# A fused hybrid decoder block on eight cores: elementwise steps of the mixer moved from ScalarE to VectorE and GpSimd, and new cost numbers in the list scheduler that orders the program

## The chip, the cores and the metric

The kernel runs on one Trainium2 chip, on 8 cores at once. Each core takes one sequence of the batch and runs the same program; the cores exchange nothing. The metric is device time in microseconds of the slowest core.

## The reference, cut to what matters

One layer on x of shape (8, 4096, 1024). A gated short convolution and a gated linear recurrence (RG-LRU) work side by side on one projection, their outputs are normalized apart and projected back, and an MLP with squared ReLU follows.

```python
h = rmsnorm(x, norm_mix_g)
u = einsum('bsd,dc->bsc', h, w_in)                 # 1024 -> 3584
gate_b, gate_c, v, x_r, g = split(u)               # 512, 512, 512, 1024, 1024
y_conv = gate_b * causal_dwconv(gate_c * v, conv_w)        # 3 taps
xr = causal_dwconv(x_r, rnn_conv_w) + rnn_conv_b           # 4 taps
r = sigmoid(block_diag(xr, w_a) + b_a); i = sigmoid(block_diag(xr, w_x) + b_x)
a = exp(-8 * r * softplus(-lam)); bx = sqrt(1 - a*a) * i * xr
h_t = a_t * h_(t-1) + bx_t                                 # scan over the sequence
y_rnn = h * gelu(g)
x = x + concat[rmsnorm(y_conv), rmsnorm(y_rnn)] @ w_out    # 1536 -> 1024
x = x + relu(rmsnorm(x) @ W1)**2 @ W2                      # 1024 -> 4096 -> 1024
out = rmsnorm(x)
```

## The kernel before, in words

A core's sequence is cut into 8 chunks of 512 positions. A chunk passes two "threads" of the program text. `mix_thread(s)` normalizes chunk s of x, transposes it to `hTa` (TensorE against `s_ident`, ScalarE copies the result out of PSUM), and then makes the 28 tiles of the w_in product, each of 8 matmuls of 128x512 into bank 0 or 1 (`win_tile`). Tiles 0 to 7 pass through gelu into `gl`. Tiles 8 to 15 are the recurrence, one j for each 128 channels, in three stages that rotate over 3 slots of temporaries (`s_t_xh`, `s_t_acc`, `s_t_tr`, `s_t_ti`, `s_t_a`): `stageA` copies the tile out of PSUM to `xh`, runs the 4 taps on VectorE into `acc`, and casts `acc` to bf16 in `xrb`; `stageA2` is two gate matmuls on `xrb` (`s_bda`, `s_bdx`) into banks 2 and 3; `stageB` is ten exponential and logarithm passes on ScalarE and one multiply on GpSimd; `stageC` is multiply, scan, multiply on VectorE, then the square `ysq` (summed by small matmuls against `s_ones`) and the scaled bf16 copy `ybf`. Tiles 16 to 27 are the short convolution, which ends in the same `ysq` and `ybf`. The w_out product (`s_ybf`) is added to the residual tiles `s_x`, whose sums of squares ScalarE takes with an activation into `s_junk`, and a second transpose makes `hTb`. `mlp_thread(s)` then makes 8 blocks of W1 (`hTb`; ScalarE's Relu into `s_rt`, GpSimd's square into `s_z`) and of W2 (`s_z`; VectorE adds each bank to `s_x`), normalizes, stores, and loads chunk s+2 into the same `s_x` buffers.

`drive` writes `mix_thread(s+1)` and `mlp_thread(s)` interleaved, 2 steps to 3. The first mixer has no MLP beside it and the last MLP no mixer. That text is not the order in which the engines work. `GraphSched.schedule` takes all operations with their dependencies, gives each a cost by `op_cost`, plays a list schedule, and writes the instructions of each engine in the order of the starts that it plays. Each engine then runs its own list strictly in that order and waits on semaphores, so costs that are off leave an engine waiting at the head of its list while later work is ready.

Weights come in float32. GpSimd's queue casts them once by DMA to bf16 in a DRAM scratch `ws` (26 blocks of 1 MB; blocks 0 to 6 are w_in, of which 4 to 6 are cast in four pieces each, then w_out and w1, w2), and SyncE's queue loads blocks from `ws` into 6 ring slots, again and again. The same SyncE queue loads x, stores y, and at the start loads the block-diagonal gate weights (`s_gl<-w_a`, `s_gl<-w_x`, two DMAs each) into the first two tiles of `gl`, from where VectorE casts them to `s_bda` and `s_bdx`. The first gelu overwrites that place.

Of the kernel before, what the change touches and what calls it, by code (L numbers as in the profile page):

```python
# [206 lines left out]
class GraphSched:  # L207

    def __init__(self):
        self.ops = []  # L210
# [15 lines left out]
    def schedule(self):  # L226
# [21 lines left out]
        utset = [getattr(ops[u[0]][1], "meta", (0, 0, None))[2] for u in units]  # L248
        lastw, readers = {}, {}
# [36 lines left out]
        WINDOW = 48  # L286
        while done < nu:
            best = None
            for e in ENGINES:
# [4 lines left out]
                for u in lst[:WINDOW]:  # L294
# [95 lines left out]
def build(NCH=NCH_FULL):  # L390
# [16 lines left out]
    with es:  # L407
# [49 lines left out]
        def emit_program(S, dry, order):  # L457
# [160 lines left out]
            def mix_thread(s):  # L618
# [26 lines left out]
                def stageA(j):  # L645
# [4 lines left out]
                    S.op("act", f_act(t["xh"][:, 3:515], banks[bi][:], AF.Copy), reads=[B_bank[bi]], writes=[Bt["xh"]])  # L650
# [7 lines left out]
                    S.op("act", f_act(xrb[sl][:], t["acc"][:, 0:T], AF.Copy), reads=[Bt["acc"]], writes=[B_xrb[sl]])  # L658
# [22 lines left out]
                def stageC(j):  # L681
# [28 lines left out]
                for j in range(4):  # L710
# [12 lines left out]
                    for k in (1, 0):  # L723
# [194 lines left out]
```

How the kernel before makes its waits and increments, by code:

```python
    def emit(self, eng, handle, sems):  # L107
        for waits, fn, signal, dma in self.lists[eng]:
            for owner, cnt in waits:
                mult = 16 if owner in self.dma_sems else 1
                handle.wait_ge(sems[owner], cnt * mult)
            if fn is None:
                continue
            ins = fn(handle)
            if dma is not None:
                ins.then_inc(sems[dma], 16)
            elif signal:
                ins.then_inc(sems[eng], 1)
```

## Time and profile before

| | us |
|---|---|
| median of 3 runs | 1975.63 (1967.82 to 2156.9) |
| profiled execution, its own time | 1968.4 |
| its span, slowest core (core 6) | 1966.9 |
| the other cores' spans | 1931.1 to 1965.7 |
| TensorE busy | 1593.3 (81%) |
| VectorE busy | 1023.1 (52%) |
| ScalarE busy | 950.8 (48%) |
| GpSimd busy | 508.8 (26%) |
| mean granted TensorE clock, core 6 | 0.921 |

The busy times are unions of intervals over the whole span; the stages of a chunk load the engines very differently, so they are to be read by stretch. A stage returns every 220 us or so, once for each chunk.

### The profile page before, as it was taken

The page shows a single profiled execution, that of the slowest core. Times are in us where ns is not written, and L with a number is a line of the kernel's source. Part 1 is how long each engine was busy: PE and PEld are TensorE (multiplying, and loading weights), DVE is VectorE, ACT ScalarE, POOL GpSimd, SP SyncE. Part 2 cuts the span into 40 slices and gives each one's busy share as a digit, 9 for nine tenths or more (in the row PEclk, how much of TensorE's full clock was granted, in tenths as well). Part 3 has the DMA queues.
Part 4 walks back from the last instruction along what each step waited for, and adds up shares of the span by engine and source line. Part 5 has one row for each costly group of instructions (what it writes and reads, how often), then busy time and mean ns, then how long its engine had stood idle before and what let it go on. Part 6 is the DMA issues. An engine that isn't in the chain of part 4 may idle for free.

```text
span 1966.9 us, 28040 instructions; the slowest of 8 cores (1931.1 to 1966.9 us)
## 1 busy us (share of the span) xinstructions
PE 1593.3 (81%) x7680; PEld 721.9 (37%) x7680; DVE 1023.1 (52%) x1367; ACT 950.8 (48%) x1707; POOL 508.8 (26%) x623
## 2 busy tenths in 40 slices
PE   0054679897899959998698959999598969999798
PEld 0021234343343424344343424344243434444343
DVE  0115443776257643676347652676337662586435
ACT  1018543953458343863448433782338534682312
POOL 1313112430225202450124302340114302241131
PEclk9995789999899979999799979999799988999899
DMA  9999999734333353343443453333533363333441
GB/s 175 106 204 146 143 162 200 187 135 162 122 144 126 132 172 137 121 147 129 155 149 128 150 172 109 128 129 135 186 129 129 129 198 111 122 128 137 163 151 64
DMA packets 72774, 282.89 MB, mean 144 GB/s; under 512 B 19504, under 2 KB 31792, under 8 KB 46000
## 3 DMA queue, kind: packets, MB, share of 16 engines
q1 hardware_dynamic: 41856, 253.82, 38.1%
q0 software_dynamic: 30768, 27.27, 13.0%
q8 instruction: 70, 1.15, 0.2%
q14 instruction: 80, 0.66, 0.1%
HBM read 291.55 MB, written 44.04 MB: 171 GB/s over the span
## 4 chain that ended last, share of the span: by engine, by line
PE 59%; issue 11%; DMA 11%; DVE 10%; ACT 8%; SPq 1%; DVEq 0%; ACTq 0%; POOL 0%; POOLq 0%
PE bank L146 57%; DVE s_t_acc L164 4%; DMA s_x<-x 4%; ACT s_t_tr L142 4%; DMA s_gl<-w_a 3%; DMA ws<-w_in 2%; PE bank L150 2%; DVE s_x L164 1%; ACT s_hTb L142 1%; DVE s_t_ti L154 1%; DVE s_t_xh L168 1%; DMA s_ring<-ws 1%; DVE s_t_acc L160 1%; SPq L185 1%; DVE s_x L154 1%
## 5 line engine op out<-in xcount | busy, mean ns | idle before, releaser
L154 DVE TENSOR_TENSOR s_x<-bank,s_x 128x512 f32<-128x512 f32 x512 | 349.5, 685 | 326.3 <-PE bank L146 316.5
L146 PE MATMUL bank<-s_ring,s_z 128*128 128x512 bf16 x2048 | 485.0, 380 | 26.8 <-DVE s_x L154 26.8
L146 PE MATMUL bank<-s_hTb,s_ring 128*128 128x512 bf16 x2048 | 486.4, 394 | 14.3 <-ACT s_hTb L142 10.8
L154 POOL TENSOR_TENSOR s_z<-s_rt 128x512 bf16<-128x512 f32 x256 | 292.0, 1141 | 725.3 <-ACT s_rt L142 703.2
L146 PE MATMUL bank<-s_hTa,s_ring 128*128 128x512 bf16 x1792 | 433.9, 392 | 55.4 <-DMA s_ring<-ws 44.0
L146 PEld LDWEIGHTS bank<-s_hTb,s_ring 128*128 128x128 bf16 x2048 | 203.7, 101 | 277.9 <-issue 60.1
L146 PEld LDWEIGHTS bank<-s_ring,s_z 128*128 128x128 bf16 x2048 | 195.2, 98 | 262.0 <-issue 41.8
L146 PEld LDWEIGHTS bank<-s_hTa,s_ring 128*128 128x128 bf16 x1792 | 176.9, 100 | 277.4 <-issue 87.0
L142 ACT ACTIVATE s_rt<-bank 128x512 f32<-128x512 f32 x256 | 150.2, 592 | 236.0 <-PE bank L146 220.4
L150 PE MATMUL bank<-s_ident,s_hn 128*128 128x128 bf16 x512 | 53.5, 268 | 210.3 <-DVE s_hn L164 119.0
L164 DVE SCALAR_TENSOR_TENSOR s_t_acc<-s_t_xh,s_pv,s_t_acc 128x512 f32<-128x512 f32 x256 | 204.8, 800 | 5.9 <-DVE s_t_acc L164 0.5
L142 ACT ACTIVATE s_junk<-s_x 128x1024 bf16<-128x1024 f32 x96 | 101.1, 1053 | 206.9 <-DVE s_x L164 122.3
L164 DVE SCALAR_TENSOR_TENSOR s_hn<-s_x,s_rs,s_gbc 128x1024 bf16<-128x1024 f32 x64 | 81.1, 1286 | 184.1 <-ACT s_rs L142 110.0
L146 PE MATMUL bank<-s_ring,s_ybf 128*128 128x512 bf16 x768 | 172.1, 381 | 3.1 <-DVE s_t_a L154 2.7
L142 ACT ACTIVATE s_t_tr<-s_t_tr 128x512 f32<-128x512 f32 x256 | 159.6, 627 | 0.0
L150 PEld LDWEIGHTS bank<-s_ident,s_hn 128*128 128x128 bf16 x512 | 42.7, 120 | 227.0 <-issue 220.4
L164 DVE SCALAR_TENSOR_TENSOR s_x<-bank,s_rsAB,s_x 128x512 f32<-128x512 f32 x128 | 95.6, 748 | 43.7 <-PE bank L146 33.1
L146 PEld LDWEIGHTS bank<-s_ring,s_ybf 128*128 128x128 bf16 x768 | 74.1, 98 | 91.4 <-issue 5.6
L154 POOL TENSOR_TENSOR s_t_ti<-s_t_ti,s_t_acc 128x512 f32<-128x512 f32 x64 | 86.9, 1357 | 73.6 <-ACT s_t_ti L142 61.8
L160 DVE TENSOR_SCALAR s_t_acc<-s_t_xh,s_pv 128x512 f32<-128x512 f32 x64 | 45.6, 713 | 112.1 <-ACT s_t_xh L142 112.1
L168 DVE TENSOR_TENSOR_SCAN s_t_xh<-s_t_a,s_hstate,s_t_ti 128x512 f32<-128x512 f32 x64 | 94.8, 1481 | 2.4
L173 POOL COPY s_hstate<-s_t_xh 128x1 f32<-128x1 f32 x64 | 51.9, 810 | 130.0 <-DVE s_t_xh L168 130.0
(61 smaller groups left out, 1058.9 us busy)
## 6 DMA issues: line engine op xcount, KB each, us to landing
s_ring<-ws SPq DMA_DIRECT2D x208, 1024.0 KB, 4.9
s_x<-x SPq DMA_DIRECT2D x32, 512.0 KB, 15.0
ws<-w POOLq DMA_DIRECT2D x16, 1024.0 KB, 171.3
y<-s_x SPq DMA_DIRECT2D x32, 512.0 KB, 3.9
ws<-w_in POOLq DMA_DIRECT2D x4, 1024.0 KB, 53.5
ws<-w_in POOLq DMA_DIRECT2D x12, 256.0 KB, 36.2
ws<-w_out POOLq DMA_DIRECT2D x3, 1024.0 KB, 86.4
s_gbc<-g_mix SPq DMA_DIRECT2D x1, 512.0 KB, 5.9
```

The source lines that it names most:

```text
L142: return _meta(lambda e: e.activation(out=out, in_=in_, func=func, **kw), "act", _free(in_), tset)
L146: return _meta(lambda e: e.matmul(out, lhsT=lhsT, rhs=rhs, start=start, stop=stop), "mm", _free(rhs))
L150: return _meta(lambda e: e.transpose(out, in_, ident), "mm", 128)
L154: return _meta(lambda e: e.tensor_tensor(out=out, in0=in0, in1=in1, op=op), "tt", _free(out))
L160: return _meta(lambda e: e.tensor_scalar(out=out, in0=in0, scalar1=s1, scalar2=s2, op0=op0, op1=op1), "ts", _free(out))
L164: return _meta(lambda e: e.scalar_tensor_tensor(out=out, in0=in0, scalar=scalar, in1=in1, op0=op0, op1=op1), "tt", _free(out))
L168: return _meta(lambda e: e.tensor_tensor_scan(out=out, data0=d0, data1=d1, initial=init, op0=ALU.mult, op1=ALU.add), "scan", _free(out))
L173: return _meta(lambda e: e.tensor_copy(out=out, in_=in_), "ts", _free(out))
L185: return _meta(lambda e: e.dma_start(out=out, in_=in_), "dma", nbytes)
```

## The change

Five flags move four kinds of step. The PSUM copy to `xh` goes from ScalarE to VectorE (`XREV_ENG`, 64 instructions), the cast to `xrb` from ScalarE to GpSimd (`XRB_ENG`, 64), the square `ysq` from ScalarE's Square to a GpSimd multiply (`YSQ_ENG`, 96), the scaled copy `ybf` from ScalarE to a VectorE tensor_scalar (`YBF_ENG`, 96). The fifth, `PRIO_PENALTY`, is 0.0 and adds nothing to the scheduler's key. `op_cost` gets new numbers, and with them every engine's list is written anew. What the diff adds beside that only prints.

```diff
 def op_cost(eng, fn):
     if kind == "mm":
-        return max(0.06, 0.012 + n / 2000.0)
+        return max(0.06, 0.005 + n / 2330.0)
     if kind == "act":
-        return 0.24 + n / 1150.0
+        return 0.2 + n / 1250.0
     if kind == "dma":
-        return 2.2 + n / 140e3 if eng == "sp" else 3.0 + n / 60e3
+        return 2.0 + n / 220e3 if eng == "sp" else 3.0 + n / 90e3
     if eng == "pool":
-        return (0.3 + n / 430.0) if kind == "tt" else (0.25 + n / 1000.0)
+        return (0.3 + n / 430.0) if kind == "tt" else (0.25 + n / 300.0 if n >= 256 else 0.25)
...
-                    key = (st, u)
+                    key = (st + upen[u], u)
...
 # stageA
-                    S.op("act", f_act(t["xh"][:, 3:515], banks[bi][:], AF.Copy), reads=[B_bank[bi]], writes=[Bt["xh"]])
+                        S.op("dve", f_copy(t["xh"][:, 3:515], banks[bi][:]), reads=[B_bank[bi]], writes=[Bt["xh"]])
...
-                    S.op("act", f_act(xrb[sl][:], t["acc"][:, 0:T], AF.Copy), reads=[Bt["acc"]], writes=[B_xrb[sl]])
+                        S.op("pool", f_copy(xrb[sl][:], t["acc"][:, 0:T]), reads=[Bt["acc"]], writes=[B_xrb[sl]])
...
 # stageC, and the same two edits with yraw at the end of the short convolution
-                    S.op("act", f_act(ysq[yi][:], ti, AF.Square), reads=[Bt["ti"]], writes=[B_ysq[yi]])
-                    S.op("act", f_act(ybf[:, 4 + j, :], ti, AF.Copy, scale=pv[:, PV_GR + j:PV_GR + j + 1]),
+                        S.op("pool", f_tt(ysq[yi][:], ti, ti, ALU.mult), reads=[Bt["ti"]], writes=[B_ysq[yi]])
+                        S.op("dve", f_ts(ybf[:, 4 + j, :], ti, pv[:, PV_GR + j:PV_GR + j + 1], None, ALU.mult),
```

**The start.** SyncE's queue before, from the gate weights on (a number behind `ring` or `cast` is the slot or the block; "waits cast4" is the completed cast of block 4):

```order
L185 DMA s_gl<-w_x 64x8x64 [waits pool]
L185 DMA s_gl<-w_x 64x8x64 [waits bd1]
L185 DMA s_ring4<-ws 128x4096 [waits cast4]
L185 DMA s_ring0<-ws 128x4096 [waits cast0]
L185 DMA s_ring1<-ws 128x4096 [waits cast1]
L185 DMA s_ring5<-ws 128x4096 [waits cast5]
L185 DMA s_ring2<-ws 128x4096 [waits cast2]
```

And now:

```order
L190 DMA s_gl<-w_x 64x8x64 [waits pool]
L190 DMA s_ring0<-ws 128x4096 [waits cast0]
L190 DMA s_gl<-w_x 64x8x64 [waits bd1]
L190 DMA s_ring1<-ws 128x4096 [waits cast1]
L190 DMA s_ring2<-ws 128x4096 [waits cast2]
L190 DMA s_ring4<-ws 128x4096 [waits cast4]
L190 DMA s_ring3<-ws 128x4096 [waits cast3]
```

The loads of blocks 0 to 2 no longer stand behind the casts of blocks 4 and 5, and the second half of w_x stands behind one of them. On GpSimd's list the new `xrb` casts stand among the last of the 16 weight casts of w1 and w2, where before all 16 stood ahead of any work of the mixer:

```order
L190 DMA ws<-w2 512x1x1024
L178 COPY s_histB<-s_t1_xh 128x3 [waits dve,pool]
L190 DMA ws<-w1 1024x1x512
L178 CAST s_xrb0<-s_t0_acc 128x512 [waits dve]
L178 COPY s_histB<-s_t2_xh 128x3 [waits dve,pool]
L190 DMA ws<-w2 512x1x1024
L178 CAST s_xrb1<-s_t1_acc 128x512 [waits dve]
L178 CAST s_xrb2<-s_t2_acc 128x512 [waits dve]
```

**The recurrence beside the MLP.** VectorE before, in the second chunk's recurrence, from one scan on:

```order
L168 SCALAR_TENSOR_TENSOR s_t_xh<-s_t_a,s_hstate,s_t_ti 128x512
L154 TENSOR_TENSOR s_x_0<-bank,s_x_0 128x512
L154 TENSOR_TENSOR s_t_ti<-s_t_xh,s_gl 128x512
L160 TENSOR_SCALAR s_t_acc<-s_t_xh,s_pv 128x512
L154 TENSOR_TENSOR s_x_0<-bank,s_x_0 128x512
L164 SCALAR_TENSOR_TENSOR s_t_acc<-s_t_xh,s_pv,s_t_acc 128x512
```

And now, from the scan of the same j:

```order
L173 SCALAR_TENSOR_TENSOR s_t_xh<-s_t_a,s_hstate,s_t_ti 128x512
L159 TENSOR_TENSOR s_x_0<-bank,s_x_0 128x512
L159 TENSOR_TENSOR s_x_1<-bank,s_x_1 128x512
L159 TENSOR_TENSOR s_t_ti<-s_t_xh,s_gl 128x512
L159 TENSOR_TENSOR s_x_1<-bank,s_x_1 128x512
L164 TENSOR_SCALAR s_ybf<-s_t_ti,s_pv 128x512
L178 COPY s_t_xh<-bank 128x512
```

VectorE has `ybf` and the copy to `xh` more for each j. Between the first and the last scan of a chunk stand 77 instructions where 66 stood, 23 of them additions to `s_x` in both. On TensorE 280 matmuls of 128x512 stand between the first and the last gate matmuls of a chunk's recurrence, where 264 stood, in each of the 7 chunks that have an MLP beside them.

**The end of a chunk.** ScalarE before, where the second transpose of one chunk meets the sums of squares of the next:

```order
L142 ACTIVATE s_hTb<-bank 128x8x128
L142 ACTIVATE s_junk,s_ss<-s_x_0 128x1024
L142 ACTIVATE s_hTb<-bank 128x8x128
L142 ACTIVATE s_junk,s_ss<-s_x_1 128x1024
L142 ACTIVATE s_hTb<-bank 128x8x128
```

And now:

```order
L147 ACTIVATE s_junk,s_ss<-s_x_0 128x1024
L147 ACTIVATE s_hTb<-bank 128x8x128
L147 ACTIVATE s_junk,s_ss<-s_x_1 128x1024
L147 ACTIVATE s_hTb<-bank 128x8x128
L147 ACTIVATE s_junk,s_ss<-s_x_2 128x1024
```

The sum of squares that needs the freshly loaded x stands one `hTb` copy earlier, ahead of all four. On SyncE's list the load of that x tile stood behind the last store of y and three ring loads; now it stands behind the three ring loads and ahead of that store.

## Rows read from the trace of the kernel before

**Rows 1.** The page, part 1: busy time, share of the span, instructions.

```profile
PE 1593.3 (81%) x7680; PEld 721.9 (37%) x7680; DVE 1023.1 (52%) x1367; ACT 950.8 (48%) x1707; POOL 508.8 (26%) x623
```

**Rows 2.** Stretches of one chunk: length, then PE, PEld, DVE, ACT, POOL busy (instructions), clock, DMA.

```profile
1000.00:1020.00 20.00, 20.00 (x94) 9.07 (x93) 10.09 (x16) 5.45 (x10) 4.67 (x6) 1.00 0.38 127
1011.40:1082.10 70.70, 62.54 (x295) 27.57 (x294) 50.81 (x68) 57.78 (x104) 29.76 (x35) 0.98 0.37 134
1082.10:1150.00 67.90, 67.56 (x341) 30.91 (x340) 46.33 (x68) 28.79 (x59) 15.29 (x24) 1.00 0.35 125
1150.00:1180.00 30.00, 8.53 (x51) 4.86 (x50) 11.24 (x11) 12.58 (x23) 0.00 (x0) 0.60 0.77 245
```

**Rows 3.** Waits in 1011.4 to 1082.1: who waited for whom, total us, times, longest.

```profile
ACT s_xrb L142 <- DVE s_t_acc L164: 7.9, 6, 3.5
DVE s_t_ti L154 <- ACT s_t_tr L142: 6.0, 3, 2.9
PE bank L146 <- ACT s_xrb L142: 3.4, 1, 3.4
```

**Rows 4.** Groups by form, whole span: xcount, busy us, mean ns, idle before and its releaser.

```profile
L142 ACT ACTIVATE s_xrb<-s_t_acc 128x512 bf16<-128x512 f32 x64 | 40.2, 629 | 71.2 <-DVE s_t_acc L164 71.2
L154 DVE TENSOR_TENSOR s_t_a<-bank,s_t_acc 128x512 f32<-128x512 f32 x32 | 21.8, 681 | 8.1 <-PE bank L146 7.7
L159 DVE TENSOR_SCALAR s_t_acc<-s_t_xh,s_pv 128x512 f32<-128x512 f32 x32 | 15.5, 486 | 2.6
L177 POOL MEMSET s_gl<- 128x1024 f32 x2 | 1.9, 952 | 56.2 <-DVE s_bda L173 56.2
```

**Rows 5.** Group of s_t_acc; then tiles s_t_acc, s_z: ns min/median/max, first and last start.

```profile
L164 DVE SCALAR_TENSOR_TENSOR s_t_acc<-s_t_xh,s_pv,s_t_acc 128x512 f32<-128x512 f32 x256 | 204.8, 800 | 5.9 <-DVE s_t_acc L164 0.5
...
L164 DVE SCALAR_TENSOR_TENSOR s_t_acc<-s_t_xh,s_pv,s_t_acc x256: 718/741/1802, 140.7 to 1802.4; 128x512 f32<-128x512 f32 x128
L154 POOL TENSOR_TENSOR s_z<-s_rt x256: 1032/1039/1840, 281.4 to 1945.1; 128x512 bf16<-128x512 f32 x128
```

**Rows 6.** Timeline of 40 to 125, all engines: start, length, instructions, idle before.

```profile
67.00 14.59 SPq L185 DMA_DIRECT2D s_gl<-w_x  x2
...
93.52 25.09 SPq L185 DMA_DIRECT2D s_ring<-ws  x6
97.91 0.85 DVE L173 CAST s_bdx<-s_gl 128x1024 bf16<-128x1024 f32 x1 [26.03 <-DMA s_gl<-w_x]
112.97 12.31 PE L146 MATMUL bank<-s_hTa,s_ring 128*128 128x512 bf16 x44 [37.82 <-DMA s_ring<-ws]
```

**Rows 7.** DMAs issued in 0 to 2.8 and 9 to 10: KB each, us to landing.

```profile
ws<-w_in POOLq DMA_DIRECT2D x1, 1024.0 KB, 29.7
...
ws<-w_in POOLq DMA_DIRECT2D x1, 256.0 KB, 85.4
```

**Rows 8.** Timeline of GpSimd, 0 to 175: the last two bursts of weight casts.

```profile
117.46 4.08 POOL L185 DMA_DIRECT2D ws<-w  x5 [18.45 <-issue]
137.04 2.33 POOL L185 DMA_DIRECT2D ws<-w  x3 [15.50 <-issue]
```

**Rows 9.** The first chunk: timelines of its first stage B and scans, and one stretch.

```profile
150.81 0.69 ACT L142 ACTIVATE s_t_tr<-bank,s_nba 128x512 f32<-128x512 f32 x1
158.98 1.28 DVE L168 TENSOR_TENSOR_SCAN s_t_xh<-s_t_a,s_hstate,s_t_ti 128x512 f32<-128x512 f32 x1
...
215.62 1.28 DVE L168 TENSOR_TENSOR_SCAN s_t_xh<-s_t_a,s_hstate,s_t_ti 128x512 f32<-128x512 f32 x1
158.90:216.90 58.00, 26.99 (x85) 8.37 (x86) 36.25 (x45) 50.10 (x91) 19.41 (x27) 0.56 1.02 136
```

**Rows 10.** Timeline of 466 to 515: the end of a chunk.

```profile
481.86 6.52 SPq L185 DMA_DIRECT2D s_x<-x  x4
...
496.65 1.06 ACT L142 ACTIVATE s_junk<-s_x 128x1024 bf16<-128x1024 f32 x1 [9.70 <-DMA s_x<-x]
...
503.52 7.28 PE L146 MATMUL bank<-s_hTb,s_ring 128*128 128x512 bf16 x24 [1.32 <-ACT s_hTb L142]
```

More of the change, by code:

```diff
@@ L21 @@
 NRING = 6
+YSQ_ENG = 1
+XRB_ENG = 1
+YBF_ENG = 1
+XREV_ENG = 1
+PRIO_PENALTY = 0.0
 STRICT = True
@@ L212, in __init__ @@
         self.final = None
+        self.cur_thread = None
+        self.thread = []
     def dma_sem(self, name):
@@ L248, in schedule @@
         utset = [getattr(ops[u[0]][1], "meta", (0, 0, None))[2] for u in units]
+        upen = [(PRIO_PENALTY if self.thread[u[0]] == 1 else 0.0) for u in units]
         lastw, readers = {}, {}
@@ L286, in schedule @@
         WINDOW = 48
+        crit = [-1] * nu
+        prev_on_eng = [-1] * nu
+        last_on_eng = {e: -1 for e in ENGINES}
         while done < nu:
@@ L320, in schedule @@
         self.sim_time = max(finish)
+        if os.environ.get("MK_CRIT"):
+            u = max(range(nu), key=lambda k: finish[k])
+            acc = {}
+            path = []
+            while u >= 0:
+                if start[u] > ready_t[u] + 1e-6 and prev_on_eng[u] >= 0:
+                    nxt, why = prev_on_eng[u], "eng"
+                else:
+                    nxt, why = crit[u], "dep"
+                kind = getattr(ops[units[u][0]][1], "meta", ("misc", 0, None))[0]
+                key = (ueng[u], kind, why, self.thread[units[u][0]])
+                seg = finish[u] - (finish[nxt] if nxt >= 0 else 0.0)
+                acc[key] = acc.get(key, 0.0) + seg
+                path.append((round(start[u], 1), ueng[u], kind, why, self.thread[units[u][0]]))
+                u = nxt
+            for k, v in sorted(acc.items(), key=lambda kv: -kv[1]):
+                print("CRIT", k, round(v, 1))
+            self.crit_path = path[::-1]
+        self.sim_busy = {e: sum(ucost[u] if not udma[u] else 0.0 for u in range(nu) if ueng[u] == e) for e in ENGINES}
         S = Sched()
@@ L649, in stageA @@
                     bi = win_tile(8 + j)
-                    S.op("act", f_act(t["xh"][:, 3:515], banks[bi][:], AF.Copy), reads=[B_bank[bi]], writes=[Bt["xh"]])
+                    if XREV_ENG:
+                        S.op("dve", f_copy(t["xh"][:, 3:515], banks[bi][:]), reads=[B_bank[bi]], writes=[Bt["xh"]])
+                    else:
+                        S.op("act", f_act(t["xh"][:, 3:515], banks[bi][:], AF.Copy), reads=[B_bank[bi]], writes=[Bt["xh"]])
                     S.op("pool", f_copy(histB[:, j, :], t["xh"][:, 512:515]), reads=[Bt["xh"]], writes=[B_histB[j]])
@@ L657, in stageA @@
                              reads=[Bt["xh"], Bt["acc"], B_pv], writes=[Bt["acc"]])
-                    S.op("act", f_act(xrb[sl][:], t["acc"][:, 0:T], AF.Copy), reads=[Bt["acc"]], writes=[B_xrb[sl]])
+                    if XRB_ENG:
+                        S.op("pool", f_copy(xrb[sl][:], t["acc"][:, 0:T]), reads=[Bt["acc"]], writes=[B_xrb[sl]])
+                    else:
+                        S.op("act", f_act(xrb[sl][:], t["acc"][:, 0:T], AF.Copy), reads=[Bt["acc"]], writes=[B_xrb[sl]])
                 def stageA2(j):
@@ L856, in build @@
         if os.environ.get("MK_VERBOSE"):
-            print("list-schedule simulated time (us):", G.sim_time, "ops", len(G.ops))
+            print("list-schedule simulated time (us):", G.sim_time, "ops", len(G.ops), {k: round(v) for k, v in G.sim_busy.items()})
         with contextlib.ExitStack() as es2:
```

34 lines of the change are left out of this document (27 added, 7 removed).

## The prediction

> **What bounds the kernel now.** I read the page first: TensorE is busy 81% of the span and no other engine comes near [rows 1], so the question is what makes TensorE stand still, and where. A table of stretches over one chunk answers that [rows 2]. A clean MLP stretch runs 94 matmuls in 20 us, 0.213 us each at clock 1.00. Three other places lose time. In the recurrence beside the MLP (1011.4 to 1082.1, from the first gate matmuls to the last) TensorE is busy 62.5 of 70.7 us; the 264 matmuls and the 14 of the gates would take 278 x 0.213 = 59.2, so 11.5 us are lost there, in each of 7 chunks. In the convolution and w_out stretch behind it nothing is lost: 67.6 of 67.9. At the end of a chunk (1150 to 1180) TensorE is busy 8.5 of 30. And the first chunk has a mixer without an MLP, behind a long start.
>
> In the recurrence stretch ScalarE is the fullest of the others, 57.8 of 70.7 against VectorE's 50.8 [rows 2]. The waits there form a ring: ScalarE waits 7.9 us for `acc` before it can cast `xrb`, VectorE waits 6.0 for ScalarE's `tr`, TensorE waits for `xrb` [rows 3]. Two engines that are each some 75 to 80% full keep each other waiting. In the first chunk ScalarE is busy 50.1 of 58.0 [rows 9], so there it is the bound itself. At the start TensorE waits 37.8 us for its first ring block [rows 6], and at a chunk's end ScalarE waits 9.7 us for a freshly loaded x tile, with three `hTb` copies behind it in its list [rows 10].
>
> **The prices.** The PSUM copy to `xh` costs ScalarE about what `xrb` does, 0.63 us [rows 4], but steps overlap: in the recurrence stretch 104 of them keep it busy 57.8 us, 0.56 each [rows 2], so the four moved steps free about 2.2 us of ScalarE for each j. On VectorE, `ybf` has a row, 0.49: same shape, one input from SBUF, one scalar [rows 4]. The copy to `xh` reads PSUM and has none: it lies between that 0.49 and the 0.68 of a multiply that reads a bank [rows 4]; I take 0.60, nearer to the latter since it reads the same bank. That makes 1.09 for each j. On GpSimd, `ysq` is `s_z`'s operation with `s_z`'s shapes: 1.04 [rows 5]. The `xrb` cast has no row: above it stands that two-input 1.04, below it half of the 0.95 of a memset of 1024 elements, 0.48 [rows 4]; I take 0.9, nearer to the multiply, since it reads and writes, together 1.94 for each j.
>
> A price that stands in no row of the operation itself is the one of VectorE and GpSimd side by side. The taps take 741 ns in the median, 800 in the mean and 1802 at most [rows 5]: the longest is a median one plus 1.06 us, a whole GpSimd multiply. On average 60 ns for each such instruction, six or seven for each j, make 0.4 us, at a GpSimd that is busy 29.8 of 70.7 [rows 2]. With 13.6 us more it is busy some 61% in place of 42%, so I add 0.3 for each j. The Trainium skill (SBUF — State Buffer, Who interferes with whom) says that VectorE instructions with two SBUF inputs, and copies and tensor_scalars in a two-port mode, and GpSimd instructions take turns at one port pair, and that the one that is late blocks for the whole instruction. By that rule the trace agrees, with the 1802, and the rule speaks against this change, which puts more on both sides of that port. Taken at its worst it is the second rival below.
>
> **Recurrence beside the MLP, 7 times.** VectorE's demand becomes 50.8 + 7 x (1.09 + 0.3) = 60.5, ScalarE's 57.8 - 7 x 2.2 = 42.4. TensorE's list now has 280 matmuls between the same gates where it had 264, so its floor is 294 x 0.213 = 62.6, and the rest of the chunk is 16 x 0.213 = 3.4 shorter. The break-even length of the stretch is therefore 70.7 + 3.4 = 74.1. ScalarE drops out of the ring of waits; VectorE and TensorE are left, 60.5 and 62.6, nearly equal, each in fixed order and coupled through banks 0 and 1, which VectorE now empties. I take 8.4 us of waiting in place of 11.5, so 71.0: a gain of 3.1, times 7 is **21.7 us**. Bounds: with almost no waits 64 (gain 10, in all 70); with waits in the old proportion to the fullest engine, 70.7/59.2 = 1.19, 74.7 (loss 4 in all).
>
> **Start.** SyncE no longer holds ring block 0 behind the cast of block 4. The cast of block 0 had landed at 2.7 + 29.7 = 32.4 and the last piece of block 4 only at 8.1 + 85.4 = 93.5, which is when the first ring load went out [rows 6, 7]. Now block 0 goes at 67.6, right behind the first half of w_x, and lands near 85. The second half of w_x, moved behind it, still waits for the first half and goes at about 82 as before; the load ahead of it may cost it a few us, so the `s_bdx` cast comes at 98 to 102 (97.9 before) and frees `gl` for the first gelu. Eight tiles of 8 x 0.213 us then end near 116, and the first copy to `xh` comes near 118, some 20 us earlier than before. But most of this is not kept: the first `xrb` cast now stands on GpSimd's list behind the fifteenth of the 16 w1 and w2 casts, and the last three of these went out only at 137.04 [rows 8]; the gap ahead of them is "issue", a wait that the profile does not name, so I leave its time where it is. So the cast runs at about 139.4, with gates behind it at 140.3, and stage B starts at 141.3 in place of 150.8 [rows 9]: **9.5 us**. Bounds: 3 if the queue holds longer, 20 if that burst comes early too.
>
> **First chunk.** From the first scan to the eighth 56.6 us pass [rows 9]. ScalarE's load in that stretch falls from 50.1 to about 35, VectorE's rises from 36.3 to 36.3 + 7 x 1.39 = 46. VectorE becomes the bound, and with some waiting I take 50: **6.5 us** of gain. Bounds: 0 (the chain of three slots, now with a GpSimd step in it, sets the pace) and 10.
>
> **Covered or cancelling.** Convolution: 4 x 0.49 us of `ybf` lie on a VectorE that is busy 46.3 of 67.9 beside a full TensorE [rows 2], so they cost nothing; the 4 squares on GpSimd, busy 15.3, neither. Without that cover they would be 2 us a chunk. At a chunk's end the sum of squares that waits for x moves one `hTb` copy earlier. The rest of the chain, from 496.65 to 503.52 [rows 10], is three rounds of transpose and copy, so one more round costs 2.3 us. Against that the x load moves ahead of a store of 0.5 MB and its ring loads no longer wait for that store. About 3.5 MB went through the queue in the 14.8 us to 496.65, so the store alone is worth 2.1 us. I book 0; bounds -2 and +3 for each of 6 chunk ends, -12 and +18 in all.
>
> **Sum.** 21.7 + 9.5 + 6.5 = 37.7 us off the profiled execution's 1968.4: 1930.7, rounded to 1930. That execution is 0.4% under the median of 1975.63 and beside the lowest of 1967.82, so I make the comparison against 1968.
>
> **Rivals.** *Relief in full.* Once ScalarE is out of the way, TensorE comes near its floor, 64 in each stretch. For it: ScalarE is in every wait of the ring [rows 3]. Against it: VectorE is then at 60.5 of 64. Time: 1968 - 70 - 16 = 1882. *The port.* Each of the two new GpSimd instructions of a j stops VectorE once for its full 1.04 us. VectorE's demand is then 50.8 + 7 x (1.09 + 2 x 1.04) = 73.0, and with the old 11.5 us of waits the stretch is 84.5: 10.4 over break-even, 73 in 7 chunks, less 16: 2025, slower. This decides against the kernel from a stretch of 82 us on. For it: the 1802 [rows 5]. Against it: the median of 741, with GpSimd busy 42% of the time, shows that most taps meet nothing. *No gain kept.* The stretch keeps its proportion of waits (74.7), the queue of GpSimd holds the start to 3 us and the slot chain keeps the first chunk as it is: 1968 + 4 - 3 = 1969. For it: GpSimd now stands in the chain of every j, behind MLP squares in fixed order.
>
> **Chances.** Forecast 0.50 (from 1912 to 1950), relief in full 0.22, no gain 0.20, the port 0.08. A measurement of this kernel tells a difference of about 2% from none, and 2% under 1968 is 1929, in the middle of the forecast's own range: slightly less than half of it counts as faster. Faster 0.22 + 0.24 = 0.46, within 2% 0.26 + 0.20 = 0.46, slower 0.08. The range takes in full relief and no gain, with some us for the chunk ends: 1880 to 1975.
>
> **What would show it.** Right: in the stretches between first and last gate matmuls, near 71 us, VectorE over 58 and ScalarE near 42; taps with a mean above 800 ns; the first ring load before 70 us and the last weight casts still near 137; the first stage B near 141; chunk ends as long as before. Wrong: a stretch under 67 or over 76, a copy to `xh` over 0.7 us, an `xrb` cast over 1.1 us, or a chunk end that moves by more than 3 us, since it counts six times.

## The result, and the profile after

The changed kernel took 1985.29 us (median of 10 runs, 1979.05 to 2176.6), the kernel before 1968.84 us on the same chip (10 runs, 1961.07 to 2156.9). Some runs of either kernel fell in a disturbed state of a die and are left out of all ratios. The ratio is **1.0093** with a 95% interval of 1.0067 to 1.0119: about 0.9% slower, where 1930 had been forecast.

The page of the changed kernel, part 1, against [rows 1]:

```profile
PE 1586.1 (80%) x7680; PEld 719.9 (36%) x7680; DVE 1208.1 (61%) x1527; ACT 784.4 (40%) x1387; POOL 662.0 (33%) x783
```

ScalarE lost 166 us and VectorE gained 185. The stretches of one chunk, first to last gate matmuls, then to the end of w_out, then the chunk end; columns as in [rows 2]:

```profile
1013.90:1088.10 74.20, 65.36 (x316) 29.02 (x315) 68.18 (x81) 49.15 (x86) 44.19 (x51) 1.00 0.36 129
1088.10:1156.80 68.70, 65.24 (x326) 29.54 (x325) 52.97 (x73) 20.40 (x44) 20.41 (x27) 1.00 0.35 125
1156.80:1182.90 26.10, 4.57 (x35) 3.13 (x33) 8.66 (x9) 9.65 (x17) 0.00 (x0) 0.56 0.79 249
```

VectorE is busy 68.2 of 74.2 us (92%) in the recurrence, against 50.8 of 70.7 before. In the second stretch TensorE now loses 3.5 of 68.7 us, where it had lost 0.3 of 67.9. The waits in 1013.9 to 1088.1, against [rows 3]:

```profile
ACT s_rt L147 <- PE bank L151: 17.1, 8, 6.6
...
POOL s_xrb L178 <- DVE s_t_acc L169: 10.6, 5, 3.4
PE bank L151 <- DVE s_x L159: 7.0, 6, 2.7
```

TensorE now waits most for VectorE, which is late with an MLP eviction (`s_x`), and ScalarE waits for TensorE. TensorE's wait for that eviction is not new. The same view of the kernel before, 1011.4 to 1082.1, has for TensorE, besides the 3.4 us for `xrb` in [rows 3],

```profile
PE bank L146 <- DVE s_x L154: 4.8, 3, 2.2
```

so TensorE's largest wait in that stretch hung on VectorE already, and the prediction did not read it.

The tiles of the moved steps and their neighbours, against [rows 4, 5]: min/median/max in ns, first and last start:

```profile
L164 DVE TENSOR_SCALAR s_ybf<-s_t_ti,s_pv x64: 471/1257/1361, 150.4 to 1787.5; 128x512 bf16<-128x512 f32 x64
L164 DVE TENSOR_SCALAR s_ybf<-s_t_a,s_pv x32: 486/486/915, 203.2 to 1817.1; 128x512 bf16<-128x512 f32 x32
L178 DVE COPY s_t_xh<-bank x64: 657/686/693, 112.0 to 1763.8; 128x512 f32<-128x512 f32 x64
L165 DVE TENSOR_SCALAR s_t_acc<-s_t_xh,s_pv x64: 533/549/1647, 112.8 to 1765.0; 128x512 f32<-128x512 f32 x64
L178 POOL CAST s_xrb<-s_t_acc x64: 611/612/1127, 136.4 to 1772.3; 128x512 bf16<-128x512 f32 x64
L159 POOL TENSOR_TENSOR s_ysq<-s_t_ti x64: 1034/1042/1489, 150.4 to 1787.0; 128x512 bf16<-128x512 f32 x64
L159 POOL TENSOR_TENSOR s_ysq<-s_t_a x32: 1041/1285/1286, 205.2 to 1817.2; 128x512 bf16<-128x512 f32 x32
```

The `ybf` cast of the recurrence takes 0.47 us alone and 1.26 in the median. GpSimd's square `ysq` waits for the same tile, so the two usually meet. Counted over all cores of this trace, 104 of the 512 pairs of the recurrence start 0.04 us apart, the cast ahead: the cast takes 1.36 and the square keeps its 1.04. In 274 the square starts 0.24 to 0.51 us ahead: the cast takes 1.21 in the mean and the square 1.34. In the other 134 the square starts 0.56 us or more after the cast, and the cast takes 0.59. In the convolution, where the tile is `s_t_a`, the square mostly starts 0.10 us behind the cast (192 of 256 pairs) and then pays (1.28; the cast keeps its 0.49). The timeline of VectorE and GpSimd at one such place and at the end of the recurrence (with the wait of TensorE that follows):

```profile
1033.21 1.36 DVE L164 TENSOR_SCALAR s_ybf<-s_t_ti,s_pv 128x512 bf16<-128x512 f32 x1
1033.25 1.04 POOL L159 TENSOR_TENSOR s_ysq<-s_t_ti 128x512 bf16<-128x512 f32 x1
...
1092.83 1.27 POOL L159 TENSOR_TENSOR s_t_ti<-s_t_ti,s_t_acc 128x512 f32<-128x512 f32 x1
1093.06 1.59 DVE L159 TENSOR_TENSOR s_t_ti<-s_t_xh,s_gl 128x512 f32<-128x512 f32 x1
...
1101.61 1.48 POOL L159 TENSOR_TENSOR s_ysq<-s_t_ti 128x512 bf16<-128x512 f32 x1
1102.12 1.26 DVE L164 TENSOR_SCALAR s_ybf<-s_t_ti,s_pv 128x512 bf16<-128x512 f32 x1
1103.05 1.22 POOL L159 TENSOR_TENSOR s_z<-s_rt 128x512 bf16<-128x512 f32 x1
1103.30 1.52 DVE L169 SCALAR_TENSOR_TENSOR s_t_acc<-s_t_xh,s_pv,s_t_acc 128x512 f32<-128x512 f32 x1
```

The VectorE instructions with SBUF inputs that start here beside a running GpSimd one are longer by roughly what GpSimd still had to do; the multiply at 1093.06, 0.68 us when alone, ends 0.6 us after GpSimd does. The wait view of TensorE in the 44.6 us from the last gate to w_out then has this:

```profile
PE bank L151 <- DVE s_t_a L159: 2.2, 1, 2.2
PE bank L151 <- DVE s_x L159: 1.0, 1, 1.0
```

The start, against [rows 6, 8, 9], in timelines, and the stretch from the first scan to the eighth; then the chunk end on ScalarE against [rows 10]:

```profile
80.48 42.37 SPq L190 DMA_DIRECT2D s_ring<-ws  x5
85.73 6.39 PE L151 MATMUL bank<-s_hTa,s_ring 128*128 128x512 bf16 x16 [15.59 <-DMA s_ring<-ws]
94.73 0.69 DVE L178 CAST s_bdx<-s_gl 128x1024 bf16<-128x1024 f32 x1 [27.86 <-DMA s_gl<-w_x]
...
136.40 0.72 POOL L178 CAST s_xrb<-s_t_acc 128x512 bf16<-128x512 f32 x1
...
139.23 0.69 ACT L147 ACTIVATE s_t_tr<-bank,s_nba 128x512 f32<-128x512 f32 x1
...
147.40:208.90 61.50, 29.57 (x104) 10.21 (x105) 54.44 (x60) 38.88 (x68) 32.74 (x41) 0.67 1.03 141
...
1173.98 1.06 ACT L147 ACTIVATE s_junk<-s_x 128x1024 bf16<-128x1024 f32 x1 [11.40 <-DMA s_x<-x]
1174.95 0.19 ACT L147 ACTIVATION_READ_ACCUMULATOR s_junk<-s_x 128x1 f32 x1
1175.04 1.00 ACT L147 ACTIVATE s_hTb<-bank 128x1024 bf16<-128x1024 bf16 x1
```

**Where the time went.** The table gives the means over six cores whose records are whole, chunks 2 to 6 of each, in us: from the first gate matmul to the last, from there to w_out, w_out, its end to the first W1 matmul, and from there to the next first gate. The kernels of the experiments stand in it too.

```
kernel             gates  conv  w_out   end  MLP   chunk  first gate of chunk 0, of chunk 1
before              71.2  46.1   24.9  24.4  57.4  224.0  142.7, 332.5
after               74.6  44.4   24.2  25.9  59.0  228.1  133.5, 323.4
e1  costs only      72.0  43.9   24.0  25.1  57.3  222.2  117.1, 309.8
e2  moves only      77.6  46.5   24.9  24.1  56.4  229.5  138.6, 321.8
e9  order kept, ybf 73.9  41.7   24.1  25.5  59.1  224.1  132.9, 322.7
e13 order kept, ysq 73.0  42.3   24.1  24.3  59.1  222.8  133.8, 321.8
e17 order kept,wait 74.0  42.7   24.6  25.0  59.1  225.2  128.3, 318.4
e10 order kept, all 74.9  42.9   24.1  26.4  59.2  227.6  125.2, 321.3
e8  costs, x load   72.1  43.9   24.0  16.3  57.6  213.8  120.0, 307.0
e16 best            71.2  41.6   24.1  16.3  58.6  211.7  131.6, 319.6
```

The order moves 16 matmuls into the gates' stretch and 8 into the MLP's, and takes 20 from the convolution's and 4 from w_out, at 0.213 us each. So of the 4.1 us that a chunk is longer, the gates' stretch has 3.4 - 3.4 = 0, the convolution stretch 4.3 - 1.7 = 2.6, the chunk end 1.5. Six chunks make 24.5, the last 1.0, the start gives back 9.1: 16.4 us, the 0.8 to 0.9% that was timed.

**The gates' stretch by kernel.** The same means for the first column, with VectorE's and ScalarE's busy time in it and what the stretch is longer than its matmuls need at 0.213 us each (280 and the 14 of the gates; 264 and 14 before):

```
kernel                gates  VectorE  ScalarE  over its matmuls
before                71.2   50.6     57.8     12.0
after                 74.6   68.1     49.0     12.0
e1  costs only        72.0   52.9     60.3      9.4
e9  order kept, ybf   73.9   63.1     52.4     11.3
e14 order kept, xrev  74.8   63.2     52.1     12.2
e13 order kept, ysq   73.0   63.4     51.4     10.4
e17 order kept, wait  74.0   65.9     49.0     11.4
e10 order kept, all   74.9   55.9     61.7     12.3
e6  ybf, new order    72.1   63.8     52.7      9.4
e16 best              71.2   56.1     55.5      8.6
```

In the order kept, taking 5 us off VectorE shortens the stretch by 1.6 us at most and in e14 not at all. The same steps on the same engines in a new order (e6 against e9) make it 1.8 us shorter. So VectorE's busy time alone does not set this stretch.

### The profile page after: what moved, and what is told of

Read it like the earlier page. It is cut to its first block, busy times and chain, and to the rows that moved or that the text cites. A ratio compares the mean times of both kernels' runs of the same rounds, so it can differ in the third digit from the quotient of the medians.

```text
span 1980.1 us, 28232 instructions; the slowest of 8 cores (1961.7 to 1980.1 us)
## 1 busy us (share of the span) xinstructions
PE 1586.1 (80%) x7680; PEld 719.9 (36%) x7680; DVE 1208.1 (61%) x1527; ACT 784.4 (40%) x1387; POOL 662.0 (33%) x783
## 4 chain that ended last, share of the span: by engine, by line
PE 63%; issue 14%; DVE 7%; DMA 7%; ACT 4%; POOL 2%; SPq 2%; DVEq 0%; ACTq 0%; POOLq 0%
PE bank L151 62%; DMA s_x<-x 5%; DMA s_gl<-w_a 3%; DVE s_t_acc L169 2%; PE bank L155 2%; DVE s_x L159 1%; SPq L190 1%; DVE s_t_xh L173 1%; DVE s_t_ti L159 1%; ACT s_t_tr L147 1%; POOL ws L190 1%; ACT s_hTb L147 1%; ACT s_junk L147 1%; POOL s_ysq L159 0%; ACT s_t_ti L147 0%
## 5 line engine op out<-in xcount | busy, mean ns | idle before, releaser
L159 POOL TENSOR_TENSOR s_z<-s_rt 128x512 bf16<-128x512 f32 x256 | 303.6, 1186 | 681.4 <-ACT s_rt L147 664.9
L151 PE MATMUL bank<-s_ring,s_z 128*128 128x512 bf16 x2048 | 490.0, 381 | 51.2 <-DVE s_x L159 51.1
L151 PE MATMUL bank<-s_hTb,s_ring 128*128 128x512 bf16 x2048 | 478.9, 389 | 11.5 <-ACT s_ss L147 7.9
L169 DVE SCALAR_TENSOR_TENSOR s_t_acc<-s_t_xh,s_pv,s_t_acc 128x512 f32<-128x512 f32 x256 | 232.9, 910 | 5.6
L155 PEld LDWEIGHTS bank<-s_ident,s_hn 128*128 128x128 bf16 x512 | 42.8, 121 | 228.7 <-issue 222.1
L173 DVE TENSOR_TENSOR_SCAN s_t_xh<-s_t_a,s_hstate,s_t_ti 128x512 f32<-128x512 f32 x64 | 102.0, 1594 | 1.4
L178 POOL CAST s_xrb<-s_t_acc 128x512 bf16<-128x512 f32 x64 | 44.0, 692 | 117.4 <-DVE s_t_acc L169 102.3
L159 POOL TENSOR_TENSOR s_ysq<-s_t_ti 128x512 bf16<-128x512 f32 x64 | 77.3, 1208 | 11.4 <-DVE s_t_ti L159 10.1
```

The source lines that it names most:

```text
L151: return _meta(lambda e: e.matmul(out, lhsT=lhsT, rhs=rhs, start=start, stop=stop), "mm", _free(rhs))
L155: return _meta(lambda e: e.transpose(out, in_, ident), "mm", 128)
L159: return _meta(lambda e: e.tensor_tensor(out=out, in0=in0, in1=in1, op=op), "tt", _free(out))
L169: return _meta(lambda e: e.scalar_tensor_tensor(out=out, in0=in0, scalar=scalar, in1=in1, op0=op0, op1=op1), "tt", _free(out))
L173: return _meta(lambda e: e.tensor_tensor_scan(out=out, data0=d0, data1=d1, initial=init, op0=ALU.mult, op1=ALU.add), "scan", _free(out))
L178: return _meta(lambda e: e.tensor_copy(out=out, in_=in_), "ts", _free(out))
```

## The experiments

I had three theories. *The meeting*: GpSimd's instructions and VectorE's exclude each other while they use SBUF, and the new square and cast do so every time. *Plain load*: VectorE has the copy and the cast to do besides its own work and is full. *The order*: the new costs give an order that loses time at the chunk ends and in the convolution.

**Costs or moves.** `e1_costs_only` keeps the new cost table and puts all four steps back on ScalarE; `e2_moves_only` is the reverse.

```diff
-YSQ_ENG = XRB_ENG = YBF_ENG = XREV_ENG = 1
+YSQ_ENG = XRB_ENG = YBF_ENG = XREV_ENG = 0
```

> The new cost table and the order that follows from it, with all four moved steps (reversal copy, xrb cast, ybf cast, ysq square) back on ScalarE. The full change stood at 1.009 of the kernel before. If the loss comes from two engines that block one another at SBUF (GpSimd reading while VectorE works), or from VectorE simply having too much to do, the stretch between two chunks' gates is back at 70 to 71 us with VectorE near 51 us busy, the earlier start of about 10 us stays, and the time is 0.990 to 1.000. If the loss comes from the order that the new costs give (the chunk ends, the convolution stretch), it stays here: 1.005 to 1.015.

> The four steps moved as in the change, under the old cost table. If blocking at SBUF or VectorE's load is the cause: VectorE over 65 us busy in the recurrence stretch of 74 us or more, and without the earlier start 1.010 to 1.020 of the time before. If the order of the new costs is the cause: 0.995 to 1.003.

Measured: costs only **0.993** (0.9905 to 0.9956), moves only **1.0156** (1.0118 to 1.0193). So the moves lose 1.6% under either table, and the table gains 0.7%. The theory that the new costs' order makes the loss falls. The start of e1 is worth a look. Without a GpSimd cast in the chain its first gates come 25.6 us earlier than before (117.1 against 142.7), but the first pass over the MLP then overtakes the weight casts: the gates of chunk 1 take 88.0 us in the mean, 16 more than later ones. The wait view of TensorE in e1 (core 1), 313 to 400 us:

```profile
PE bank L151 <- DMA s_ring<-ws: 14.5, 3, 6.9
```

Of 25.6 us some 7 are kept. With the cast on ScalarE as well, then, the transfer of weights takes most of an earlier start back.

**Which step.** One step at a time back on ScalarE; the planner makes a new order each time.

```diff
-YBF_ENG = 1        # e6; likewise YSQ_ENG in e4, XREV_ENG in e5, XRB_ENG in e7
+YBF_ENG = 0
```

> The changed kernel with only the square back on ScalarE. Blocking at SBUF by GpSimd's square as the cause: the ybf cast on VectorE falls to about 0.5 us, VectorE to about 60 us busy in the stretch, time 0.985 to 0.995. VectorE's load from copy and cast alone as the cause: 1.004 to 1.009, since both are still there.

> The changed kernel with only the reversal copy (PSUM to s_t_xh, 0.68 us each on VectorE) back on ScalarE; the changed kernel stood at 1.009, the new costs alone at 0.993, so the four moved steps together cost 1.6%. If VectorE's total load is the cause, taking 0.68 us of the 8.5 us per scan off it gives back as much as its share, about 0.005: 1.003 to 1.006. If only what GpSimd blocks counts, the copy (which reads PSUM and is not seen lengthened) gives nothing back: 1.007 to 1.011.

> The changed kernel with only the ybf cast back on ScalarE, so VectorE loses 1.08 us per scan, while GpSimd still makes the square and the xrb cast. By VectorE's load: about 0.006 given back, 1.002 to 1.005. By blocking between GpSimd's square and VectorE: the square then overlaps VectorE's next two-input operations in place of the cast, and lengthens them; less than half comes back, 1.005 to 1.009.

> The changed kernel with only the xrb cast back on ScalarE. On GpSimd it takes 0.69 us after a wait for VectorE and stands right ahead of the gate matmuls, and VectorE's scan runs beside it. If it is a cost of its own (blocking, or GpSimd still busy when the scan's input is ready), 1.003 to 1.006; if it costs nothing, 1.008 to 1.011.

Measured: `ysq` back 1.004 (1.0015 to 1.0065), `xrev` back 1.0006 (0.9995 to 1.0017), `ybf` back **0.987** (0.985 to 0.989), `xrb` back 1.008 (1.006 to 1.01). Only `xrb` came out as a step without a price; `ybf` gives back 2.2%, more than all four together. For `xrev` and `ybf` that is outside both of the ranges that I had given. The gains add to 3.8% of a 1.6% loss, so a new order is part of each result, and the same edits had to be made in one and the same order.

**The order kept.** Here the program is planned with all steps where the change has them, and only when the planned list is written out is the instruction handed to ScalarE, at its planned place.

```diff
                 eng, fn, rd, wr, signal, dma = ops[i]
+                eng, fn = getattr(fn, "swap", (eng, fn))
```

> The changed kernel's order as it was planned, and only the ybf cast issued by ScalarE at its planned place, so that nothing is reordered. With the cast planned on ScalarE as well the time was 0.987, and 1.009 with it on VectorE, a difference of 2.2% for an instruction of 1.08 us in some 96 places (104 us, 5% of the span, of VectorE). If the engine that runs it makes the difference, 0.985 to 0.993. If the order that the planner chose for it does, 1.003 to 1.010.

> The changed kernel's order, and only the square issued by ScalarE at its planned place. With a memset in the square's place the time was 1.002 (of 1.009), and the ybf cast fell from 1.04 to 0.85 us in the mean. If GpSimd's square matters through its meeting with VectorE, the cast falls below 0.6 us and the time to 0.995 to 1.002. If only VectorE's own load counts, 1.006 to 1.010.

> The changed kernel's order, and only the reversal copy (0.68 us, eight to a chunk) issued by ScalarE at its planned place. The ybf cast, 12 to a chunk and 1.04 us each, gave 1.4% in the same way. By load alone the copy gives 8 x 0.68 against 12 x 1.04, or 0.6%: 1.001 to 1.005. If the copy's time was hidden (it waits for TensorE in any case), 1.007 to 1.011.

> The changed kernel's planned order with all four steps issued by ScalarE at their planned places. With the planner knowing where they run the new costs gave 0.993. If VectorE's load makes the loss, 0.985 to 0.998. If the order planned around the moved steps makes it, 1.005 to 1.015.

Measured, against 1.0093: `ybf` **0.9952** (0.9933 to 0.9971), `ysq` **0.992** (0.9887 to 0.9954), `xrev` 1.0078 (1.0049 to 1.0106), all four 1.0039 (1.0019 to 1.006). e9 lies between its two ranges and e13 below both. Either partner of the pair gives back 1.4 to 1.7% when it is taken away; the reversal copy, 0.69 us in every recurrence step, gives nothing that can be measured. That is not what load alone would do: the square was never on VectorE, and without it the time is that of the four steps on ScalarE (0.992 against 0.993), the whole loss of the moves. With `ysq` gone from GpSimd, the cast of e13 reads

```profile
L164 DVE TENSOR_SCALAR s_ybf<-s_t_ti,s_pv x64: 471/486/1491, 142.6 to 1753.7; 128x512 bf16<-128x512 f32 x64
```

and the stretches of one of its chunks, gates, then convolution:

```profile
992.60:1064.80 72.20, 66.65 (x315) 29.28 (x314) 63.18 (x81) 51.02 (x90) 37.97 (x46) 0.98 0.38 135
1064.80:1107.60 42.80, 41.50 (x213) 18.66 (x211) 32.72 (x50) 14.94 (x27) 12.14 (x20) 1.00 0.38 130
```

The same 81 instructions of VectorE take 5.0 us less. In the convolution stretch the same matmuls stand in 42.8 us in place of 44.6, and the table shows it for e9, e13 and e17 alike: near the 41.8 that its matmuls need. With all four on ScalarE at places planned for other engines the gain is smaller, between the two ranges that I had given (ScalarE 61.56 of 75.1 us in a chunk's gates); I read e10 as a plan that no longer fits, which no run shows by itself.

**The meeting alone.** `e3_fill` keeps the order and replaces the square by a memset that reads nothing; it leaves out the squares, so its norm is not the reference's, and it serves for timing alone. `e15_ysq_after` and `e17_pin_after` leave every step on its new engine and make the square wait for the cast; e17 keeps the order and adds the wait in the 80 of 96 places where the cast stands first in the plan, e15 lets the planner know. The edit of e15, cut:

```diff
-S.op("pool", f_tt(ysq[yi][:], ti, ti, ALU.mult), reads=[Bt["ti"]], ...)
+S.op("pool", f_tt(ysq[yi][:], ti, ti, ALU.mult), reads=[Bt["ti"], B_ybf[4 + j]], ...)
```

> The changed kernel in exactly its order, but GpSimd's square ysq is replaced by a memset of a 128x1024 bf16 tile: about as long (some 0.95 us against 1.21), written to SBUF, nothing read. The squares are left out, so the norm's scales are not the reference's. If a reading GpSimd instruction and VectorE's cast and two-input operations exclude each other, VectorE's ybf cast falls from 1.08 us to near 0.5, VectorE's busy time in the 74 us stretch from 68 to about 60, the stretch to 70 to 71, and the time to 0.985 to 0.995. If VectorE's own load is the cause, the cast still takes near 1.1 us and the time stays at 1.005 to 1.010.

> The changed kernel, with GpSimd's square made to wait for VectorE's ybf cast of the same tile, so that they can't meet; the planner knows of the wait, and its order changes with it. If the meeting is what costs, the cast takes 0.5 us, and the time is 0.995 to 1.003. If the square then meets VectorE's next operation and lengthens that by as much, the cast is short, VectorE's sum is what it was, and the time stays at 1.005 to 1.012.

> The changed kernel in its own order, with the one dependency added that GpSimd's square waits for VectorE's cast of the same tile (in 80 of the 96 places; in the other 16 the square stands first in the plan and nothing is changed). All four steps stay on their new engines. If the meeting makes the loss, the cast falls from 1.04 us to 0.5 or 0.6 and the time to 0.990 to 0.998. If the square then only lengthens the next VectorE operation instead, the cast is short and the time 1.004 to 1.012. If the gain of e15 came from its order, the same 1.004 to 1.012, with VectorE's sum down all the same.

Measured: the memset 1.0018 (0.9999 to 1.0038), the wait with a new order **0.9933** (0.9907 to 0.9959), the wait with the order kept **1.0018** (1.0002 to 1.0035). e15 lies a little below its lower range, e17 between its two. The tile of the cast in e17, and the timeline at the place of 1033.21 above:

```profile
L164 DVE TENSOR_SCALAR s_ybf<-s_t_ti,s_pv x64: 469/475/1267, 144.8 to 1768.8; 128x512 bf16<-128x512 f32 x64
...
1022.03 0.48 DVE L164 TENSOR_SCALAR s_ybf<-s_t_ti,s_pv 128x512 bf16<-128x512 f32 x1
1022.66 1.04 POOL L159 TENSOR_TENSOR s_ysq<-s_t_ti 128x512 bf16<-128x512 f32 x1 [0.69 <-DVE s_ybf L164]
```

A wait added to the slower kernel made it 0.75% faster, with no work moved: about half of the 1.6% that the moves lose is the meeting of these two instructions itself. In the table above 1.7 us of the 2.9 that a chunk of e17 is shorter lie in the convolution and 0.6 in the gates' stretch. What e13 gives back beyond that is not taken apart. VectorE's busy time in the gates' stretch falls from 65.9 us (e17) to 63.4 (e13), so some of it is the square's meeting with what VectorE does next; but e13 also takes the squares off GpSimd, whose own lateness no run tests alone.

The memset, which only writes, blocks the cast as well: beside it the casts from `s_t_ti` took 895 ns in the mean and those from `s_t_a` 1168, where a free one takes 0.48 us. So my expectation that only a *reading* instruction would block falls, and e3, whose time lies between its two ranges, did not decide between meeting and load. The Trainium skill (SBUF — State Buffer, Who interferes with whom) says that a tensor_scalar can enter a two-port mode, and that in such a mode it takes the shared pair from GpSimd for the whole instruction or is fully blocked by it. If this cast runs in such a mode, which no run shows by itself, the trace with its 1168 ns agrees.

**The chunk end.** The wait of ScalarE for a loaded x tile, with `hTb` copies behind it, was there before [rows 10] and stays. The planner prices that load as `2.0 + n/220e3`, 4.4 us; the issues of the changed kernel, KB each and median us to landing, say

```profile
s_x<-x SPq DMA_DIRECT2D x32, 512.0 KB, 14.1
```

Three kernels price it at 15 us and change nothing else: `e12_before_xload` from the kernel before, `e8_costs_xload` from e1, `e11_ybf_xload` from e6.

```diff
+    if kind == "xload":
+        return 15.0
```

> The new costs with the four steps on ScalarE (0.993 alone), and in the scheduler's table the load of x for the norm put at 15 us, so that on ScalarE the four hTb copies and the first rt stand ahead of the junk pass that waits for x at a chunk's end. If the chunk end is set by hTb standing behind that wait (TensorE starts the W1 matmuls some 10 us after the x load has landed nowhere near needed), each of six ends gives back 5 to 10 us: 0.963 to 0.978. If TensorE then waits for the rest (rt, or the ring's weights), under 2 us each: 0.987 to 0.993.

> The changed kernel with the ybf cast back on ScalarE (0.987) and the load of x priced at 15 us in the table (which took the new costs from 0.993 to 0.961, 10 us at each of six chunk ends). The two lie in different stretches of a chunk: if they add, 0.953 to 0.958. If ScalarE's order at the chunk end is another one with three steps gone, and the junk pass still stands ahead of a hTb copy, 0.965 to 0.985.

> The kernel before, with the load of x alone priced at 15 us. If ScalarE's wait for x ahead of the hTb copies is all that holds the chunk end, it gives back the same 8 to 10 us at each of six ends as under the new costs: 0.968 to 0.976. If the gain needed the new costs' order around it (the rt evictions behind the junk pass, the ring), 0.990 to 1.000.

Measured: **0.961** (0.9594 to 0.9627), **0.9551** (0.953 to 0.9573) and **0.9711** (0.9685 to 0.9736). The gain is 2.9 to 3.2% on any of them and adds to the rest. ScalarE at a chunk end of e8, timeline:

```profile
1103.96 1.06 ACT L147 ACTIVATE s_junk<-s_x 128x1024 bf16<-128x1024 f32 x1 [3.85 <-DVE s_x L169]
...
1108.34 1.02 ACT L147 ACTIVATE s_hTb<-bank 128x1024 bf16<-128x1024 bf16 x1 [2.64 <-PE bank L155]
1110.67 1.02 ACT L147 ACTIVATE s_hTb<-bank 128x1024 bf16<-128x1024 bf16 x1 [1.31 <-PE bank L155]
1113.00 1.02 ACT L147 ACTIVATE s_hTb<-bank 128x1024 bf16<-128x1024 bf16 x1 [1.31 <-PE bank L155]
1115.34 1.02 ACT L147 ACTIVATE s_hTb<-bank 128x1024 bf16<-128x1024 bf16 x1 [1.31 <-PE bank L155]
```

In the order that the new price gives, no x tile is waited for; the four copies go at the pace of transposes, and the chunk end falls from 25 us to 16.3.

**Towards a better kernel.** e16 keeps only GpSimd's two steps, e18 only its cast; both with the new costs and the x load at 15.

```diff
-YBF_ENG = XREV_ENG = 1      # e18: YSQ_ENG too
+YBF_ENG = XREV_ENG = 0
```

> As e11 (three steps moved, the load of x at 15 us: 0.955), and the reversal copy back on ScalarE too, so that only GpSimd's square and xrb cast are moved. If VectorE is still the bound in the recurrence stretch without ybf, 0.948 to 0.953. If TensorE is by then (280 matmuls of it take some 65 of the 72.5 us), or the planner's order decides, 0.953 to 0.962.

> As e16 (0.952), with the square back on ScalarE too, so that of the four steps only the xrb cast is moved to GpSimd; the new costs and the load of x at 15 us. With all four back it was 0.961. If GpSimd's square still costs VectorE something with ybf gone, 0.946 to 0.951. If ScalarE, which has 96 squares more, is as late for the rest, 0.953 to 0.962.

Measured: **0.9522** (0.9489 to 0.9555) and 0.959 (0.9568 to 0.9612). The best beats both kernels, at 1874.36 us in the median; it is not clearly apart from e11 (0.9551, up to 0.9573). With no VectorE cast waiting for the same tile, the square on GpSimd is a gain: 0.7% over the version that leaves it on ScalarE.

## Why the prediction was wrong

- **Start: right in its cause, its size in part luck.** Forecast was a stage B 9.5 us earlier (150.8 to 141.3). Over the six whole cores stage B came 13.6 us earlier (149.0 to 135.5) and the first gates 9.2 (142.7 to 133.5); the first chunk gives back what lies between, and 9.1 us are kept. On the profiled core the first `xrb` cast came at 136.4 (forecast 139.4), behind the weight casts' last burst as argued, and the first ring block fed TensorE at 85.7 (near 85).
- **First chunk: none of the 6.5 us.** Forecast 50 us between first and eighth scan, measured 60.2 (147.4 to 207.6) against 56.6; from its first gates to those of the next chunk it takes 190 us as before. VectorE, which I had put at 46, was busy 54.4 of 61.5.
- **Recurrence beside the MLP: the step that failed.** I took 71.0 against a break-even of 74.1 and measured 74.2 in the profiled chunk, 74.6 in the mean: none of the 21.7 us. The step is the wait: "ScalarE drops out of the ring of waits", and so "8.4 us of waiting in place of 11.5". Over the floor of 62.6 the profiled chunk has 11.6, and the means are 12.0 before and 12.0 after. So the relief of ScalarE took no waiting away. With the same 280 matmuls, the new costs and the four steps on ScalarE it is 9.4 (e1, in an order of its own), and without the `ybf` move too (e6). What spoke against the step stood in the rows of before: TensorE's wait for `xrb`, 3.4 us, was taken for its share in the ring, and its larger one for VectorE's `s_x`, 4.8, was left out, and the change puts its load on that same engine.
- **The demands in that sum were off too.** VectorE's was 60.5 forecast and 68.2 measured, ScalarE's 42.4 and 49.2. On VectorE six casts and six copies stand between the gates, not seven. They and the rest of the 17.4 us are: 6.1 for the casts (3.4 booked; 1.01 each here, 1.08 over the whole run, for a price of 0.49), 4.1 for the copies (4.2 booked), 0.7 for one eviction more, and 6.5 for the older instructions (2.1 booked). Of the meetings I took an average, as if they fell at random over GpSimd's busy share; two instructions that are released by the same tile met in 378 of 512 cases. The row from which 0.49 came [rows 4] showed no such partner. On ScalarE 23 of the moved instructions left the stretch, where 4 x 7 had been counted, and five others joined it. That VectorE's demand alone makes the wait is not shown: in the order kept it can fall to 63 us with the stretch still at 73.0 to 74.8.
- **Convolution: "they cost nothing" was wrong.** The cover named was a full TensorE, but its matmuls wait for banks that VectorE empties; the casts and the stalls there cost 2.6 us a chunk, and e9 and e13 give at least 2 of them back. That is the larger part of the loss.
- **Chunk end: 1.5 us a chunk.** Within the bounds of -2 and +3. Single chunk ends range from 21.6 to 26.2 us before and from 22.7 to 27.6 after; ScalarE's wait for x loads in them is 5.7 to 10.2 us before and 8.5 to 13.4 after. Why the mean moved was not tried apart; e8 takes the whole wait away.
- **The rivals.** *The port* was the right mechanism and sign with a chance of 0.08. It took 2.08 us per step and 2025 us in all; measured in the profiled chunk were 3.1 us on the six casts and 6.5 on the older instructions, 1.6 per step. Its evidence, the 1802 ns of [rows 5], was weighed by the median of 741, which says how often taps are hit today, not how often a new pair will be. *No gain kept* has the nearest time (1969), and its reason, waits in proportion to the fullest engine, gave 74.7 for the stretch (74.6 in the mean); but it had put the start at 3 us, so the near total is in part luck. *Relief in full* rested on ScalarE being in every wait, which the 4.8 us for `s_x` contradict; taking it out made VectorE the fullest at 92%.
- The rule of the Trainium skill (SBUF — State Buffer, Who interferes with whom) held in what matters: one of the two blocks while the other works, here a cast of 0.47 us that takes 1.26. The page says that who issues first gets the pair. By the start times of the profile that can't be told: the cast starts ahead of the square by 0.04 us in the recurrence and pays, by 0.10 in the convolution and does not. The copy out of PSUM was not hit in any of 64 cases (693 ns at most).

What stays open: what holds the gates' stretch at 73 to 75 us in this order once the pair is apart; and how the 1.6% of the moves divides between the meeting, GpSimd's own load and the planner's order, since a new order alone moves a result by about 1% either way (`ysq` back: 0.992 in the kept order, 1.004 in a new one; all four back: 1.0039 and 0.993).

## What to carry to other kernels

Before moving a step to VectorE or GpSimd, look at what releases it: two SBUF instructions on these engines that one tile releases can meet in most iterations (here three of four), and the price came near the other one's whole length (0.79 to 0.89 us beside a square of 1.04); a false dependency that separates them can pay. Read also which engine the bound engine already waits for, all of its rows, before loading more on that one. To judge one moved step of a planned program, hold the order fixed and swap only the engine; otherwise the new order is in the number. And compare the planner's prices with landings in the trace: one load priced at 4.4 us that takes 14 let a wait stand on an in-order engine ahead of the critical copies; the right price was worth 3%, more than the whole change cost.

## What the runs showed of the hardware

- GpSimd blocks VectorE's bf16 cast of a 128x512 tile also when it only writes: beside a memset of 0.95 us the cast of the convolution took 1.17 us in the mean (0.48 alone).
- Which of the pair pays changes within a tenth of a microsecond: with the square starting 0.04 us behind the cast, the cast paid (1.36, square 1.04); with 0.10 us behind it, the square did (1.28, cast 0.49).
- A one-input VectorE instruction is hit as well as a two-input one (1.26 for 0.47 us; the `acc` bias step 1647 ns at most for 533), but the copy from PSUM is not, nor the eviction `s_x<-bank,s_x` (684 to 687 ns in the mean in every kernel, 695 at most).
- GpSimd's cast of 128x512 from f32 to bf16 takes 0.61 us in the median, its two-input multiply of the same size 1.04.
